# Attention scores of a decoder layer as three products of rounded and remaining parts of q and k

## The chip, the cores and the metric

The kernel runs on one core of one Trainium2 chip. The metric is device time in microseconds (us) of one execution. The engines that matter here are TensorE (PE for its matmuls, PEld for its weight loads), VectorE (DVE) and ScalarE (ACT); each takes its own instructions in the order in which the program lists them. They wait for each other through semaphores. SyncE (SP) and GpSimd (POOL) only start transfers.

## The reference

One decoder layer over 512 tokens of width 1024, float32, with weights drawn at random. What the change touches is the attention in the middle:

```python
h = rms_norm(x, attn_norm)
proj = einsum('bsd,de->bse', h, w_in)            # q, k, v of both groups
mq, mk = rms_norm per head, then rotary          # 8 heads of 64 (block-sparse group)
dq, dk = rms_norm per head, then rotary          # 4 heads of 2 maps of 64 (differential group)
moba_out = softmax(mask(mq @ mk.T * 64**-0.5)) @ mv
a        = softmax(map 0) - lam * softmax(map 1) # same scores, q block by q block
diff_out = rms_norm(a @ dv) * (1 - lambda_init)
x = x + concat(moba_out, diff_out) @ w_out
x = x + (silu(h2 @ w_gate) * (h2 @ w_up)) @ w_down   # h2 = rms_norm(x, ffn_norm)
```

With 512 tokens and blocks of 256 the sparse group is plain causal attention. So every one of the two times eight head maps needs scores q k^T of 512 by 512 below the diagonal.

## The kernel before, in words

The heads are handled as eight pairs (pairs 0 to 3 sparse, 4 to 7 differential; a differential pair is the two maps of one head). The two heads of a pair lie on partitions 0 to 63 and 64 to 127 of every q and k tile. Most products are made of float32 numbers split in two parts: `w_hi` is a copy rounded to the type that PE reads at full rate (ACT writes it), `w_lo` is the remainder (DVE subtracts), and `product` (L1473 to L1475) adds hi·hi, hi·lo and lo·hi. The scores are the exception: `scores` (L1537) multiplies `q_ready` and `k_ready` as float32, one call per head, for one block `qt` of 128 queries against `(qt+1)*128` keys; two calls per block, into the PSUM banks 2 and 3. The trace shows each float32 call as two MATMUL records with a weight load each.

The pairs are software-pipelined. While PE computes the scores, turned probabilities (`turn_p`, L1550) and outputs (`heads_out`, L1567 and L1575) of pair t, it fills the gaps with the 24 projection steps of pair t+1 (`fill`, each step one `product` of 512 columns). The last of them frees `v_evac` on ACT (L608), which copies v out of PSUM bank 0, and the first step of the pair after that waits for this copy. Near the end of pair t, DVE makes q and k of pair t+1 ready: `q_rope` (three operations, the last one L978), `scales` (a chain of small operations and the spread L965), `k_rope` (three operations, the last one L978 again), and `k_norm` (L1002), which needs `spread_k` (L1513) on PE. Then DVE splits a projection weight (`project_lo`, L936) and, in the sparse group, the mixed output (`mix_lo`, L1053). ACT's counterpart of that stretch is `project_hi` (L549), `v_evac`, `mix_hi` (L649).

The next pair then begins on PE with one projection step and `scores(t, 0)`. From there a chain runs through three engines: DVE adds the mask and takes the maximum (`maxima`, first operation L1011), ACT takes the exponentials (`exps`, L622), DVE scales them (`norm`, L1030 and L1031, or L1033 and L1036), PE turns them (L1550). `scores(t, 1)` waits for the exponentials of block 0, since it writes the same banks.

The order on every engine is written out by hand: pairs 1 to 3 and pairs 5 and 6 are hardware loops, pairs 0, 4 and 7 stand on their own. After the attention follow the output projection and the feed-forward part, which the change leaves alone.

Of the kernel before, what the change touches and what calls it, by code (L numbers as in the profile page):

```python
# [40 lines left out]
P = 128  # L41
# [90 lines left out]
def build(nc, x, wt, vec, gain2, lams, ident_in, mask_in, cos_in, sin_in, out):  # L132
    with ExitStack() as ctx:
# [58 lines left out]
        r2 = r1 + 32 * KB  # L192
        VF, _ = place("v_turned", [P, TT, P], F32, r2)
        QF, _ = place("q_ready", [P, SEQ], F32, r2 + 8 * KB)
        KF, _ = place("k_ready", [P, SEQ], F32, r2 + 10 * KB)
        SQQ, _ = place("q_squared", [P, SEQ], F32, r2 + 16 * KB)
        SQK, _ = place("k_squared", [P, SEQ], F32, r2 + 18 * KB)
# [101 lines left out]
        v_turn = sem("v_turned")  # L299
        vf_s = sem("v_turned_ready")  # L300
        sc_s = sem("scores_ready")
        masked = sem("scores_masked")
# [242 lines left out]
        def _(act):  # L545
# [90 lines left out]
            def o_squares(t):  # L636
# [6 lines left out]
                ins.then_inc(o_sq, 1)  # L643

            def mix_hi(t, moba):
# [25 lines left out]
            k_evac(0, False)  # L671
            v_evac(0)
            project_hi(0, 4)


# [10 lines left out]
            pt_copy(0, 2, True)  # L686
            pt_copy(0, 3, True)
            v_evac(1)
            project_hi(1, 4)
            mix_hi(0, True)  # L690

            with act.Fori(1, MOBA_PAIRS) as t:
# [10 lines left out]
                pt_copy(t, 2, True)  # L703
                pt_copy(t, 3, True)
                project_hi(t + 1, 4)
                v_evac(t + 1)
                mix_hi(t, True)
# [11 lines left out]
            pt_copy(4, 2, False)  # L719
            pt_copy(4, 3, False)  # L720
            project_hi(5, 4)
            v_evac(5)

            with act.Fori(MOBA_PAIRS + 1, PAIRS - 1) as t:
# [12 lines left out]
                mix_hi(t - 1, False)  # L737
                pt_copy(t, 3, False)
                project_hi(t + 1, 4)
                v_evac(t + 1)  # L740

# [165 lines left out]
        def _(dve):  # L907
# [72 lines left out]
            def q_rope(p):  # L980
                if from_(p, 1):
                    dve.wait_ge(sc_s, p * 4)
                rope(p, QG, QR, QS, QF, q_ev, q_rot, q_step)

            def k_rope(p):
# [11 lines left out]
            def k_norm(p):  # L997
                dve.wait_ge(kb_s, p + 1)
                dve.wait_ge(k_step, p * 3 + 3)
                if from_(p, 1):  # L1000
                    dve.wait_ge(sc_s, p * 4)
                nc.vector.tensor_tensor(KF[:], KS[:], ps[:, 7], ALU.mult).then_inc(kn_s, 1)  # L1002

            def maxima(t, qt):
# [95 lines left out]
            scales(0)  # L1100
            k_rope(0)
            k_norm(0)
            project_lo(0, 4)
            dve.wait_ge(lam_s, 1)
# [14 lines left out]
            scales(1)  # L1119
            k_rope(1)  # L1120
            project_lo(1, 4)
            k_norm(1)
            mix_lo(0, True)

            with dve.Fori(1, MOBA_PAIRS) as t:
# [12 lines left out]
                scales(t + 1)  # L1138
                k_rope(t + 1)
                k_norm(t + 1)  # L1140
                project_lo(t + 1, 4)
                mix_lo(t, True)
# [13 lines left out]
            scales(5)  # L1156
            k_rope(5)
            k_norm(5)
            project_lo(5, 4)

            with dve.Fori(MOBA_PAIRS + 1, PAIRS - 1) as t:
# [14 lines left out]
                scales(t + 1)  # L1176
                k_rope(t + 1)
                k_norm(t + 1)
                project_lo(t + 1, 4)

# [289 lines left out]
        def _(pe):  # L1470
# [54 lines left out]
            def scores(t, qt):  # L1525


                W = (qt + 1) * P
                qs = slice(qt * P, W)
                if qt == 0:  # L1530
                    pe.wait_ge(q_step, t * 3 + 3)
                    pe.wait_ge(kn_s, t + 1)
                if from_(t, 1) or qt >= 1:
                    pe.wait_ge(ex_s, t * 8 + 2 * qt)
                rows = (slice(0, HEAD), slice(HEAD, P))
                for a in range(2):
                    ins = nc.tensor.matmul(ps[:, 2 + a, 0:W], QF[rows[a], qs], KF[rows[a], 0:W], start=True,  # L1537
                                           stop=True, skip_group_check=True)
                ins.then_inc(sc_s, 1)
# [134 lines left out]
            mean_squares(1)  # L1674
            fill(2)
            heads_out(0, 0, True)
            spread_k(1)
            heads_out(0, 1, True)

            with pe.Fori(1, MOBA_PAIRS) as t:  # L1680
# [42 lines left out]
            turn_p(4, 3, False)  # L1723
            fill(5)
            heads_out(4, 0, False)
            spread_k(5)
            heads_out(4, 1, False)

            with pe.Fori(MOBA_PAIRS + 1, PAIRS - 1) as t:
# [20 lines left out]
                turn_p(t, 3, False)  # L1750
                fill(5)
                heads_out(t, 0, False)
                spread_k(t + 1)
                heads_out(t, 1, False)

# [227 lines left out]
```

## Time and profile before

| what | value |
|---|---|
| three timed runs | 622.35, 622.22, 621.08 us; median 622.22 us |
| the profiled execution | 621.3 us, its span 619.5 us |
| PE busy | 600.8 us (97% of the span) |
| DVE busy | 483.7 us (78%) |
| ACT busy | 311.4 us (50%) |
| chain that ended last | PE 87%, DVE 7%, issue 2%, ACT 2% |
| granted TensorE clock | 1.00 in every stretch from 36 us on, that is 2.4 GHz |

A page of the profile shows one execution. Busy time counts an engine as busy while any of its instructions runs. The chain that ended last is followed back from the last instruction, at each step to what released it; a line with a large share there is one whose cost reaches the end. The attention lies between 36 and 262 us of the span, the feed-forward part from about 296 us on.

### The profile page before, as it was taken

To read this page: it belongs to the slowest core of one execution; us is meant where nothing else is said; L and a number is where in the kernel's file an instruction comes from. 1 tells how busy PE (TensorE), PEld (TensorE's weight loads), DVE (VectorE), ACT (ScalarE), POOL (GpSimd) and SP (SyncE) were. 2 spreads that over 40 slices of the span, in tenths; PEclk is the share of its full clock that TensorE was granted. 3 is DMA by queue.
4 is the path that set the end of the run, shared out by engine and by line. 5 is a ranking of instruction groups with operands and counts; after the bars stand their busy time and mean duration, and the time that the engine had idled before them with its cause. 6 is when DMAs were issued, how large, how long until landed. Compare 5 with 4: busy or idle time off the path is not lost.

```text
span 619.5 us, 10404 instructions
## 1 busy us (share of the span) xinstructions
PE 600.8 (97%) x3774; PEld 515.5 (83%) x3774; DVE 483.7 (78%) x821; ACT 311.4 (50%) x533; POOL 28.1 (5%) x28
## 2 busy tenths in 40 slices
PE   5999999999999889999999999999999999999997
PEld 5867677776777576878999999999999998888886
DVE  3867777787687888678878787788778877999774
ACT  5445546364545454445653644445444555555551
POOL 0000000000000000000000000000000012145200
PEclk9999999999999999999999999999999999999999
DMA  8324040322314051512413422333213449699901
GB/s 306 92 70 129 1 136 17 119 59 77 102 35 137 0 169 68 170 36 95 178 35 136 137 71 85 119 136 130 75 69 136 136 125 260 196 190 204 198 35 68
DMA packets 32953, 70.31 MB, mean 114 GB/s; under 512 B 3344, under 2 KB 3728, under 8 KB 32912
## 3 DMA queue, kind: packets, MB, share of 16 engines
q1 hardware_dynamic: 26896, 58.22, 28.0%
q0 software_dynamic: 6016, 11.54, 10.6%
q8 instruction: 27, 0.44, 0.3%
q14 instruction: 14, 0.11, 0.1%
HBM read 63.45 MB, written 2.10 MB: 106 GB/s over the span
## 4 chain that ended last, share of the span: by engine, by line
PE 87%; DVE 7%; issue 2%; ACT 2%; DMA 1%; SPq 0%; DVEq 0%; ACTq 0%
PE ps L1473 26%; PE ps L1474 25%; PE ps L1475 25%; PE ps L1537 3%; PE ps L1550 2%; PE ps L1505 2%; PE ps L1567 1%; DMA w_raw<-wt 1%; DVE w_lo L954 1%; ACT probs L622 1%; PE ps L1575 1%; DVE w_lo L936 1%; PE ps L1796 1%; DVE residual L1205 0%; DVE small L1014 0%
## 5 line engine op out<-in xcount | busy, mean ns | idle before, releaser
L1473 PE MATMUL ps<-h_sum_parts,w_hi 128*128 128x256 f32 x432 | 120.6, 279 | 0.7 <-ACT q_kept L806 0.7
L1474 PE MATMUL ps<-h_sum_parts,w_hi 128*128 128x256 f32 x432 | 120.9, 280 | 0.0
L1475 PE MATMUL ps<-h_sum_parts,w_lo 128*128 128x256 f32 x432 | 120.5, 279 | 0.0
L1473 PE MATMUL ps<-h_parts,w_hi 128*128 128x512 f32 x192 | 81.2, 423 | 2.7 <-DVE h_parts L1071 2.4
L1473 PEld LDWEIGHTS ps<-h_sum_parts,w_hi 128*128 128x128 f32 x432 | 81.2, 188 | 0.9 <-ACT q_kept L806 0.9
L1474 PEld LDWEIGHTS ps<-h_sum_parts,w_hi 128*128 128x128 f32 x432 | 81.1, 188 | 0.0
L1475 PEld LDWEIGHTS ps<-h_sum_parts,w_lo 128*128 128x128 f32 x432 | 80.8, 187 | 0.0
L1475 PE MATMUL ps<-h_parts,w_lo 128*128 128x512 f32 x192 | 75.4, 393 | 0.0
L1474 PE MATMUL ps<-h_parts,w_hi 128*128 128x512 f32 x192 | 75.0, 391 | 0.0
L622 ACT ACTIVATE probs<-ps,small 128x128 f32<-128x128 f32 (+3 forms) x64 | 39.0, 614 | 51.8 <-DVE small L1017 51.8
L1473 PE MATMUL ps<-w_hi,hidden_parts 128*128 128x512 f32 x154 | 59.9, 389 | 0.0
L1475 PE MATMUL ps<-w_hi,hidden_parts 128*128 128x512 f32 x154 | 59.9, 389 | 0.0
L1474 PE MATMUL ps<-w_lo,hidden_parts 128*128 128x512 f32 x154 | 59.9, 389 | 0.0
L1474 PE MATMUL ps<-h_first_parts,w_hi 128*128 128x256 f32 x192 | 53.8, 280 | 0.0
L1473 PE MATMUL ps<-h_first_parts,w_hi 128*128 128x256 f32 x192 | 53.7, 280 | 0.0
L1475 PE MATMUL ps<-h_first_parts,w_lo 128*128 128x256 f32 x192 | 53.6, 279 | 0.0
L1473 PEld LDWEIGHTS ps<-h_parts,w_hi 128*128 128x128 f32 x192 | 36.2, 189 | 19.8 <-issue 13.7
L954 DVE TENSOR_TENSOR w_lo<-w_raw,w_hi 128x1024 fp32r<-128x1024 f32 x29 | 35.3, 1222 | 16.4 <-ACT w_hi L584 16.4
L1475 PEld LDWEIGHTS ps<-h_parts,w_lo 128*128 128x128 f32 x192 | 36.0, 188 | 8.2
L954 DVE TENSOR_TENSOR w_lo<-w_raw_odd,w_hi 128x1024 fp32r<-128x1024 f32 x25 | 30.5, 1221 | 13.2 <-ACT w_hi L584 13.2
L1474 PEld LDWEIGHTS ps<-h_parts,w_hi 128*128 128x128 f32 x192 | 36.2, 189 | 5.3
L529 POOL DMA_DIRECT2D w_raw_odd<-wt x12 | 14.6, 1214 | 541.3 <-DVE w_lo L1313 541.3
(175 smaller groups left out, 1248.7 us busy)
## 6 DMA issues: line engine op xcount, KB each, us to landing
w_raw<-wt SPq DMA_DIRECT2D x61, 512.0 KB, 4.2
w_raw_odd<-wt SPq DMA_DIRECT2D x24, 512.0 KB, 4.2
w_raw_odd<-wt POOLq DMA_DIRECT2D x12, 512.0 KB, 7.8
down_raw<-wt SPq DMA_DIRECT2D x6, 512.0 KB, 11.0
w_raw<-wt POOLq DMA_DIRECT2D x5, 512.0 KB, 10.2
residual<-x SPq DMA_DIRECT2D x4, 512.0 KB, 5.1
q_rotated<-q_gained SPq DMA_DIRECT2D x32, 64.0 KB, 2.0
k_rotated<-k_gained SPq DMA_DIRECT2D x32, 64.0 KB, 2.0
```

What stands on the lines that cost most here:

```text
L529: pool.dma_start(down_raw("B11", c).rearrange("p (f n) -> p f n", n=SEQ), down_rows(role, c), accum_op=ALU.add).then_inc(tb_added[c], 16)
L622: nc.scalar.activation(PR[qt % 2][:, a, 0:W], ps[:, 2 + a, 0:W], ACT.Exp, bias=NB[:, i:i + 1], scale=RQ[:, i:i + 1], accum_out=SUM[:, i:i ...
L936: nc.vector.tensor_tensor(WL[:, slot], RAW[:, slot], WH[:, slot].bitcast(F32), ALU.subtract).then_inc(w_lo, 1)
L954: nc.vector.tensor_tensor(WL[:, n % SLOTS], product_source(n), WH[:, n % SLOTS].bitcast(F32), ALU.subtract).then_inc(c_lo, 1)
L1473: nc.tensor.matmul(dst, lh, rh, start=start, stop=False, skip_group_check=True)
L1474: nc.tensor.matmul(dst, lh, rl, start=False, stop=False, skip_group_check=True)
L1475: return nc.tensor.matmul(dst, ll, rh, start=False, stop=stop, skip_group_check=True)
L1505: ins = nc.tensor.matmul(ps[:, 7, c:c + 2], SQ[:, tt * P:(tt + 1) * P], IND, start=True, stop=True, skip_group_check=True)
L1537: ins = nc.tensor.matmul(ps[:, 2 + a, 0:W], QF[rows[a], qs], KF[rows[a], 0:W], start=True, stop=True, skip_group_check=True)
L1550: ins = nc.tensor.transpose(ps[:, bank, kt * P:(kt + 1) * P], PR[qt % 2][:, a, kt * P:(kt + 1) * P], ident[:])
L1567: ins = nc.tensor.matmul(ps[rows, 6, qs], VF[:, kt, rows], PT[:, a, kt, qs], start=kt == 0, stop=kt == TT - 1, skip_group_check=True)
L1575: ins = nc.tensor.matmul(ps[:, 6, qs], PT[:, 0, kt, qs], VF[:, kt], start=kt == 0, stop=kt == qt, skip_group_check=True)
```

## The change

`q_ready` and `k_ready` are each split in two: ACT copies a rounded part (`q_hi`, `k_hi`), DVE subtracts it from the whole (`q_lo`, `k_lo`), into two new tiles `q_parts` and `k_parts`. `scores` then makes three products, hi·hi, hi·lo and lo·hi, and issues them for the two heads in turn, six calls per block instead of two. Two of the four new operations per pair stand on ACT, two on DVE. Their places: on ACT `q_hi`, `v_evac`, `project_hi`, `k_hi` follow each other, where `project_hi` and `v_evac` stood (for pairs 0 and 1 `v_evac` stood first before, too; for pair 0 `q_hi` comes behind it). On DVE `q_lo`, `k_norm`, `k_lo`, `project_lo` follow `k_rope`. On PE one projection step moves from ahead of `heads_out` to behind `spread_k`.

```diff
+            def k_hi(p):
+                act.wait_ge(kn_s, p + 1)
+                if from_(p, 1):
+                    act.wait_ge(sc_s, p * 4)
+                nc.scalar.activation(KP[:, 0], KF[:], ACT.Copy).then_inc(kh_s, 1)
...
             k_evac(0, False)
             v_evac(0)
+            q_hi(0)
             project_hi(0, 4)
+            k_hi(0)
...
             pt_copy(0, 3, True)
+            q_hi(1)
             v_evac(1)
             project_hi(1, 4)
+            k_hi(1)
             mix_hi(0, True)
 
             with act.Fori(1, MOBA_PAIRS) as t:
...
                 pt_copy(t, 3, True)
+                q_hi(t + 1)
+                v_evac(t + 1)
                 project_hi(t + 1, 4)
-                v_evac(t + 1)
+                k_hi(t + 1)
                 mix_hi(t, True)
...
+            def k_lo(p):
+                dve.wait_ge(kh_s, p + 1)
+                nc.vector.tensor_tensor(KP[:, 1], KF[:], KP[:, 0].bitcast(F32), ALU.subtract).then_inc(kl_s, 1)
...
             k_rope(1)
+            q_lo(1)
+            k_norm(1)
+            k_lo(1)
             project_lo(1, 4)
-            k_norm(1)
             mix_lo(0, True)
 
             with dve.Fori(1, MOBA_PAIRS) as t:
...
                 k_rope(t + 1)
+                q_lo(t + 1)
                 k_norm(t + 1)
+                k_lo(t + 1)
                 project_lo(t + 1, 4)
                 mix_lo(t, True)
...
                 if qt == 0:
-                    pe.wait_ge(q_step, t * 3 + 3)
-                    pe.wait_ge(kn_s, t + 1)
+                    pe.wait_ge(ql_s, t + 1)
+                    pe.wait_ge(kl_s, t + 1)
                 if from_(t, 1) or qt >= 1:
                     pe.wait_ge(ex_s, t * 8 + 2 * qt)
                 rows = (slice(0, HEAD), slice(HEAD, P))
-                for a in range(2):
-                    ins = nc.tensor.matmul(ps[:, 2 + a, 0:W], QF[rows[a], qs], KF[rows[a], 0:W], start=True,
-                                           stop=True, skip_group_check=True)
+                for n, (i, j) in enumerate(((0, 0), (0, 1), (1, 0))):
+                    for a in range(2):
+                        ins = nc.tensor.matmul(ps[:, 2 + a, 0:W], QP[rows[a], i, qs], KP[rows[a], j, 0:W], start=n == 0,
+                                               stop=n == 2, skip_group_check=True)
                 ins.then_inc(sc_s, 1)
...
                 turn_p(t, 3, True)
-                fill(5)
+                fill(4)
                 heads_out(t, 0, True)
                 spread_k(t + 1)
-                fill(1)
+                fill(2)
                 heads_out(t, 1, True)
```

The loops of pairs 5 and 6 and pair 4 are changed in the same way, without `mix_hi` and `mix_lo` at this place.

On ACT, at the end of the loop of pairs 1 to 3, from the last copy of the turned probabilities on, there stands before (`w_hi` is the rounded weight of a projection two pairs ahead, `v_by_dim` the copy of v):

```order
L632 ACTIVATE probsT<-ps 128x4x128
L549 ACTIVATE w_hi<-w_raw 128x1024
L605 REGISTER_ALU
L608 ACTIVATE v_by_dim<-ps 128x512
L649 ISA
L649 ACTIVATE mixed_parts<-ps 128x512
```

And after the change, at the same place:

```order
L636 ACTIVATE probsT<-ps 128x4x128
L651 REGISTER_ALU
L653 REGISTER_ALU
L654 ACTIVATE q_parts<-q_ready 128x512
L612 ACTIVATE v_by_dim<-ps 128x512
L553 ACTIVATE w_hi<-w_raw 128x1024
L661 ACTIVATE k_parts<-k_ready 128x512
L667 ISA
L667 ACTIVATE mixed_parts<-ps 128x512
```

The weight's copy has moved from ahead of the copy of v to behind it, and the new copy of k stands behind both.

On DVE, at the end of the same loop, from the last step of `k_rope` on, there stands before:

```order
L978 TENSOR_TENSOR k_roped<-k_roped,k_rotated 128x512
L1002 TENSOR_TENSOR k_ready<-k_roped,ps 128x512
L935 REGISTER_ALU
L936 TENSOR_TENSOR w_lo<-w_raw,w_hi 128x1024
L1053 ISA
L1053 TENSOR_TENSOR mixed_parts<-ps,mixed_parts 128x512
```

And after it:

```order
L1006 TENSOR_TENSOR k_roped<-k_roped,k_rotated 128x512
L1015 TENSOR_TENSOR q_parts<-q_ready,q_parts 128x512
L1034 TENSOR_TENSOR k_ready<-k_roped,ps 128x512
L1038 TENSOR_TENSOR k_parts<-k_ready,k_parts 128x512
L963 REGISTER_ALU
L964 TENSOR_TENSOR w_lo<-w_raw,w_hi 128x1024
L1089 ISA
L1089 TENSOR_TENSOR mixed_parts<-ps,mixed_parts 128x512
```

One subtraction now stands ahead of `k_ready`; the other, which waits for ACT's copy of k, stands ahead of the split of the weight and of the mixed output.

On PE, over the end of the loop, from `spread_k` to the scores of block 0, there stands before:

```order
L1513 MATMUL ps<-ident,k_rstd_spread 128x128 x4
L1473 MATMUL ps<-h_parts,w_hi 128x512
L1474 MATMUL ps<-h_parts,w_hi 128x512
L1475 MATMUL ps<-h_parts,w_lo 128x512
L1567 MATMUL ps<-probsT,v_turned 64x256 x2
L1567 MATMUL ps<-probsT,v_turned 64x128 x2
L1680 REGISTER_ALU
L1680 COMPARE_AND_BRANCH
L1473 MATMUL ps<-h_parts,w_hi 128x512
L1474 MATMUL ps<-h_parts,w_hi 128x512
L1475 MATMUL ps<-h_parts,w_lo 128x512
L1537 MATMUL ps<-k_ready,q_ready 128x128 x2
```

And after it, the last eleven rows up to the scores:

```order
L1519 MATMUL ps<-h_parts,w_hi 128x512
L1520 MATMUL ps<-h_parts,w_hi 128x512
L1521 MATMUL ps<-h_parts,w_lo 128x512
L1614 MATMUL ps<-probsT,v_turned 64x256 x2
L1614 MATMUL ps<-probsT,v_turned 64x128 x2
L1728 REGISTER_ALU
L1728 COMPARE_AND_BRANCH
L1519 MATMUL ps<-h_parts,w_hi 128x512
L1520 MATMUL ps<-h_parts,w_hi 128x512
L1521 MATMUL ps<-h_parts,w_lo 128x512
L1584 MATMUL ps<-k_parts,q_parts 128x128 x6
```

The two float32 calls have become six; two projection steps stand between `spread_k` and the last outputs instead of one, and the last of them still ends at the same distance from the scores.

## Rows read from the trace of the kernel before

**Rows 1.** Stretches: length, PE, PEld, DVE, ACT, POOL busy, clock, DMA share, GB/s.

```profile
92.00:120.00 28.00, 28.00 (x149) 19.91 (x148) 20.64 (x49) 14.49 (x34) 0.00 (x0) 1.00 0.24 75
300.00:505.00 205.00, 204.95 (x1741) 204.74 (x1739) 168.02 (x167) 103.42 (x128) 0.00 (x0) 1.00 0.30 101
```

**Rows 2.** Chain that ended last, pieces of pair 2: start, us, what.

```profile
81.52 1.68 PE ps L1505 x16
...
92.22 0.42 PE ps L1537 x4
...
99.12 0.85 PE ps L1537 x4
...
103.38 1.06 PE ps L1537 x4
```

**Rows 3.** Timeline of PE, first 0.2 us of one scores block: start, us, instruction.

```profile
159.29 0.70 PE L1537 MATMUL ps<-k_ready,q_ready 64*128 64x512 f32 x2
```

**Rows 4.** Timeline of PEld, the same block.

```profile
159.29 0.30 PEld L1537 LDWEIGHTS ps<-k_ready,q_ready 64*128 64x128 f32 x4 [0.37 <-issue]
```

**Rows 5.** Timeline of PE, two neighbouring projection matmuls.

```profile
140.17 0.40 PE L1475 MATMUL ps<-h_parts,w_lo 128*128 128x512 f32 x1
140.40 0.39 PE L1473 MATMUL ps<-h_parts,w_hi 128*128 128x512 f32 x1
```

**Rows 6.** Timeline of all engines, from pair 2 to pair 3; brackets: idle before, releaser.

```profile
117.71 0.69 DVE L1002 TENSOR_TENSOR k_ready<-k_roped,ps 128x512 f32<-128x512 f32 x1 [1.88 <-PE ps L1513]
...
118.41 0.60 ACT L608 ACTIVATE v_by_dim<-ps 128x512 f32<-128x512 f32 x1 [4.78 <-PE ps L1475]
...
120.02 0.49 PE L1537 MATMUL ps<-k_ready,q_ready 64*128 64x128 f32 x4
120.09 0.69 DVE L1053 TENSOR_TENSOR mixed_parts<-ps,mixed_parts 128x512 f32 x1 [0.56 <-ACT mixed_parts L649]
...
120.69 0.42 DVE L1011 TENSOR_TENSOR ps<-ps,mask 128x256 f32<-128x256 f32 x1
...
122.78 0.20 ACT L622 ACTIVATION_READ_ACCUMULATOR probs<-ps,small 128x1 f32 x1
...
123.41 0.28 DVE L1031 TENSOR_SCALAR probs<-probs,small 128x128 f32<-128x128 f32 x1
...
123.80 0.44 PE L1550 MATMUL ps<-ident,probs 128*128 128x128 f32 x2
```

**Rows 7.** Timeline of ACT, two weight copies back to back.

```profile
70.70 2.00 ACT L549 ACTIVATE w_hi<-w_raw 128x1024 fp32r<-128x1024 f32 x2
```

**Rows 8.** Timeline of DVE, from pair 0 to pair 1.

```profile
61.55 0.69 DVE L978 TENSOR_TENSOR k_roped<-k_roped,k_rotated 128x512 f32<-128x512 f32 x1
...
64.75 0.43 DVE L1011 TENSOR_TENSOR ps<-ps,mask 128x256 f32<-128x256 f32 x1 [0.18 <-PE ps L1537]
```

**Rows 9.** Timeline of PE and DVE, from pair 4 to pair 5.

```profile
172.98 1.06 PE L1575 MATMUL ps<-v_turned,probsT 128*128 128x128 f32 x8
...
175.21 0.43 DVE L1011 TENSOR_TENSOR ps<-ps,mask 128x256 f32<-128x256 f32 x1 [0.20 <-PE ps L1537]
```

**Rows 10.** Timeline of DVE, from pair 5 to pair 6.

```profile
201.57 0.69 DVE L978 TENSOR_TENSOR k_roped<-k_roped,k_rotated 128x512 f32<-128x512 f32 x1
...
202.96 1.22 DVE L936 TENSOR_TENSOR w_lo<-w_raw,w_hi 128x1024 fp32r<-128x1024 f32 x1
...
204.09 0.43 DVE L1011 TENSOR_TENSOR ps<-ps,mask 128x256 f32<-128x256 f32 x1
```

**Rows 11.** Timeline of DVE, from pair 6 to pair 7.

```profile
230.45 0.69 DVE L978 TENSOR_TENSOR k_roped<-k_roped,k_rotated 128x512 f32<-128x512 f32 x1
...
233.86 0.43 DVE L1011 TENSOR_TENSOR ps<-ps,mask 128x256 f32<-128x256 f32 x1 [0.81 <-PE ps L1537]
```

**Rows 12.** Timeline of ACT and DVE, beginning of pair 0.

```profile
32.87 0.60 ACT L608 ACTIVATE v_by_dim<-ps 128x512 f32<-128x512 f32 x1 [6.12 <-PE ps L1475]
...
37.13 0.43 DVE L1011 TENSOR_TENSOR ps<-ps,mask 128x256 f32<-128x256 f32 x1 [1.43 <-PE ps L1537]
```

More of the change, by code:

```diff
@@ L193, in build @@
         VF, _ = place("v_turned", [P, TT, P], F32, r2)
+        QP, _ = place("q_parts", [P, 2, SEQ], F32R, r2 + 4 * KB)
         QF, _ = place("q_ready", [P, SEQ], F32, r2 + 8 * KB)
         KF, _ = place("k_ready", [P, SEQ], F32, r2 + 10 * KB)
+        KP, _ = place("k_parts", [P, 2, SEQ], F32R, r2 + 12 * KB)
         SQQ, _ = place("q_squared", [P, SEQ], F32, r2 + 16 * KB)
@@ L300, in build @@
         vf_s = sem("v_turned_ready")
+        qh_s, ql_s = sem("q_hi_ready"), sem("q_lo_ready")
+        kh_s, kl_s = sem("k_hi_ready"), sem("k_lo_ready")
         sc_s = sem("scores_ready")
@@ L643, in o_squares, with q_hi @@
                 ins.then_inc(o_sq, 1)
+            def q_hi(p):
+                act.wait_ge(q_step, p * 3 + 3)
+                if from_(p, 1):
+                    act.wait_ge(sc_s, p * 4)
+                nc.scalar.activation(QP[:, 0], QF[:], ACT.Copy).then_inc(qh_s, 1)
+            def k_hi(p):
+                act.wait_ge(kn_s, p + 1)
+                if from_(p, 1):
+                    act.wait_ge(sc_s, p * 4)
+                nc.scalar.activation(KP[:, 0], KF[:], ACT.Copy).then_inc(kh_s, 1)
             def mix_hi(t, moba):
@@ L720, in _ @@
             pt_copy(4, 3, False)
+            q_hi(5)
+            v_evac(5)
             project_hi(5, 4)
-            v_evac(5)
+            k_hi(5)
             with act.Fori(MOBA_PAIRS + 1, PAIRS - 1) as t:
@@ L738, in _ @@
                 pt_copy(t, 3, False)
+                q_hi(t + 1)
+                v_evac(t + 1)
                 project_hi(t + 1, 4)
-                v_evac(t + 1)
+                k_hi(t + 1)
             project_hi(8, 2)
@@ L981, in q_rope, with q_lo @@
                 if from_(p, 1):
-                    dve.wait_ge(sc_s, p * 4)
+                    dve.wait_ge(qh_s, p)
                 rope(p, QG, QR, QS, QF, q_ev, q_rot, q_step)
+            def q_lo(p):
+                dve.wait_ge(qh_s, p + 1)
+                nc.vector.tensor_tensor(QP[:, 1], QF[:], QP[:, 0].bitcast(F32), ALU.subtract).then_inc(ql_s, 1)
             def k_rope(p):
@@ L1000, in k_norm @@
                 if from_(p, 1):
-                    dve.wait_ge(sc_s, p * 4)
+                    dve.wait_ge(kh_s, p)
                 nc.vector.tensor_tensor(KF[:], KS[:], ps[:, 7], ALU.mult).then_inc(kn_s, 1)
+            def k_lo(p):
+                dve.wait_ge(kh_s, p + 1)
+                nc.vector.tensor_tensor(KP[:, 1], KF[:], KP[:, 0].bitcast(F32), ALU.subtract).then_inc(kl_s, 1)
             def maxima(t, qt):
@@ L1101, in _ @@
             k_rope(0)
+            q_lo(0)
             k_norm(0)
+            k_lo(0)
             project_lo(0, 4)
@@ L1157, in _ @@
             k_rope(5)
+            q_lo(5)
             k_norm(5)
+            k_lo(5)
             project_lo(5, 4)
@@ L1177, in _ @@
                 k_rope(t + 1)
+                q_lo(t + 1)
                 k_norm(t + 1)
+                k_lo(t + 1)
                 project_lo(t + 1, 4)
@@ L1674, in _ @@
             mean_squares(1)
-            fill(2)
+            fill(1)
             heads_out(0, 0, True)
             spread_k(1)
+            fill(1)
             heads_out(0, 1, True)
@@ L1723, in _ @@
             turn_p(4, 3, False)
-            fill(5)
+            fill(4)
             heads_out(4, 0, False)
             spread_k(5)
+            fill(1)
             heads_out(4, 1, False)
@@ L1750, in _ @@
                 turn_p(t, 3, False)
-                fill(5)
+                fill(4)
                 heads_out(t, 0, False)
                 spread_k(t + 1)
+                fill(1)
                 heads_out(t, 1, False)
```

## The prediction

> **What bounds the kernel now.** I read the stretches first, then the chain that ended last, then the timelines of the seven places where one pair hands over to the next. In the stretch of pair 2, PE is busy 28.00 of 28.00 us, DVE 20.64 and ACT 14.49 [rows 1]; the reader is to see there that time taken from PE is gained and time in which PE waits is lost, one for one, while the two other engines have room on average. The averages hide the handovers. At the one from pair 2 to 3 [rows 6] four things lie close together: PE reaches the scores of block 0 at 120.02; DVE starts the mask (L1011) at 120.69; the exponentials of block 0 end at 122.98 (122.78 + 0.20) and the scaling of the probabilities at 123.69 (123.41 + 0.28), and PE turns these at 123.80. So that chain has at most 0.1 us to spare: whatever delays L1011 by more delays PE. ACT, beside it, stands idle for 4.78 us until the last projection step of PE lets it copy v (L608, 118.41), and DVE 1.88 us ahead of `k_ready`.
>
> **The scores themselves.** The four float32 records of a block take 0.42, 0.85 and 1.06 us for 128, 384 and 512 keys [rows 2], so 0.21 us fixed plus 0.213 us per 128 keys. Two matmuls are under way within the first 0.2 us of a block [rows 3]; I read these as the two heads, whose operands lie on different partitions, and a block as two rounds of 0.107 us per 128 keys, the heads side by side. The new form is three rounds of the rounded type. Its rate for all 128 rows is 0.23 us for 512 columns [rows 5] and 204.95 / 1741 = 0.118 us for 256 [rows 1]; 384 lies between, 0.17. For 128 columns no row has it; the weight load sets a floor, 1.68 / 16 = 0.105 us in the mean-square matmuls of 2 columns [rows 2]. That no row has the rounded type on 64 rows is the unknown here. Low end: as fast, and nothing of the fixed 0.21 us left. High end: the rate of float32, where one product costs 0.213 us per 128 keys, which would make 0.21 + 3 × 0.85 = 2.77 us of the 1.06. I take the full rate with the fixed part kept, since the type does run at full rate in the neighbouring instructions. Then 512 keys take 0.21 + 3 × 0.23 = 0.90 (0.16 less), 384 keys 0.21 + 3 × 0.17 = 0.72 (0.13 less), 256 keys 0.56, 128 keys 0.53. The last two don't count, since what follows them waits for something else (below). Gain: 0.29 us per pair, 2.3 us for eight; at the low end 0.42 more per pair, 3.4 us.
>
> The Trainium skill (TensorE: Matmul & The Clock Gate, Part 3, The mechanism) says that a weight load overlaps a matmul in flight only where the row groups differ. Here all four loads of a block, two per row group, begin and end within 0.30 us [rows 4], while its matmuls last 1.06. So the trace goes against the rule, and I keep its consequence as a rival.
>
> **The four new operations.** `q_hi` falls into ACT's 4.78 us and `q_lo` into DVE's 1.88 us: nothing in pairs 1 to 3. `k_hi` is not hidden. It stands behind `project_hi`, and that now behind `v_evac`, which can't start before 118.41, because the last projection step keeps its distance from the scores. Copies on ACT follow each other 0.10 us before the recorded end (two of 1.05 us take 2.00, [rows 7]). So: `v_evac` 118.41, `project_hi` 118.91, `k_hi` 119.86 to 120.46 (0.60 as L608), `k_lo` on DVE from 120.50 to 121.19, the scores of block 0 at about 121.3 where PE stands ready at 120.02.
>
> That wait is not the whole price. Queued behind `k_lo` on DVE are `project_lo` and `mix_lo`, which now come ahead of L1011. A 512-column operation lets the next start after 0.60 (120.09 to 120.69, [rows 6]), the split after 1.13 (202.96 to 204.09, [rows 10]). L1011 starts at 120.50 + 0.60 + 1.13 + 0.60 = 122.83 instead of 120.69: 2.14 later, 2.05 with the 0.1 to spare. The scores of block 0 end at 121.9 and are hidden by it. Nothing gives the delay back, as PE has no other idle time in the pair. Nobody else waits: the late weight split serves the ninth projection step of the next pair; the load that refills its buffer stands in SP's queue behind the next pair's rotations; `mix_hi`, queued behind `k_hi`, has until the next outputs.
>
> The other handovers, with the same steps:
> - pair 0: `v_evac` 32.87 [rows 12], `q_hi` ends 33.97, `q_lo`, `k_norm` to 35.29, `k_hi` to 35.93, `k_lo` 35.97, L1011 37.70 for 37.13: 0.57.
> - 0 to 1: `k_rope`'s last step at 61.55, `q_lo` 62.15, `k_norm` 62.75 to 63.44, `k_hi` to 64.08, `k_lo` 64.12, L1011 66.45 for 64.75 [rows 8]: 1.70.
> - 4 to 5: the last projection step now ends as the second outputs start, 172.98 [rows 9]; `v_evac` about 173.15, `k_hi` 174.60, `k_lo` 175.24, L1011 (no `mix_lo` here) 176.97 for 175.21: 1.76.
> - 5 to 6: `q_lo` 202.17, `k_norm` 202.77 to 203.46, `k_hi` to 204.10, `k_lo` 204.14, L1011 205.87 for 204.09 [rows 10]: 1.78.
> - 6 to 7: the same from 230.45: L1011 234.75 for 233.86 [rows 11]: 0.89.
>
> **Sum.** 0.57 + 1.70 + 3 × 2.05 + 1.76 + 1.78 + 0.89 = 12.85, less 2.3: 10.5 us. The profiled execution took 621.3 us, which gives 631.8. It lies 0.9 below the median of the runs (622.22), inside their spread of 1.3; I add half of that: 632.3.
>
> **Rivals.**
> 1. The heads do not run side by side in the new form: six rounds. 384 keys take 0.21 + 6 × 0.17 = 1.23, 512 take 1.59, so 0.91 more per pair than before instead of 0.29 less, and 256 keys (0.91) end 0.2 behind the probabilities: 1.4 × 8 = 11 us more, 643. Against it: rows 3 show the pair side by side, and the new order alternates the heads. 7%.
> 2. Each round waits for its weights, the skill's rule told above. Its price is two more loads of 0.105 us per block: 0.93 and 1.11 us, 0.13 more than before instead of 0.29 less, 0.42 × 8 = 3.4 us: 635.7. For it: the 0.21 us fixed. Against it: rows 4. 7%.
> 3. The handover is covered and the products alone decide: faster. The place is `k_lo`; the price per pair is 0 instead of about 2, and 621.3 + 0.45 − 2.3 = 619.5 remains. It decides from the point where `k_lo` ends before 119.9 and the split behind it before 120.7, so 1.3 and 2.1 us sooner than I have it. For it: ACT and DVE are idle for a quarter of the stretch and more. Against it: ACT takes its instructions in order, and the 4.78 us ended by PE's last step show that `v_evac` can't come sooner. 5%.
>
> **Chances and range.** The forecast has 81%. Its own bounds are 3.4 us below for faster rounds, and 0.3 us per handover either way, some 2 us. The range from 628.5 to 637.5 holds this and rival 2; left out are rivals 1 and 3 and the tails, under 2 in 10. A measurement of this kernel tells no change from one of 0.2%, 1.2 us. Faster 0.04 (rival 3), same 0.01, slower 0.95.
>
> **What would show it.** In the changed kernel, PE should stand idle ahead of the scores of block 0 of pairs 1 to 6, released by DVE's subtraction into `k_parts`, about 1.3 us in the sparse loop, and again ahead of block 1, released by the exponentials; ACT's copy into `k_parts` should start where the weight's copy ends; L1011 should follow `mix_lo` without a gap; a sparse pair should take 29.8 us instead of 28.0; a block of 512 keys some 0.9 us. The prediction is wrong if PE waits nowhere for `k_parts`, or if a block of 512 keys takes over 1.06 us.

## The result: 633.95 us, 1.85% slower, and the profile after

The changed kernel takes 633.95 us (median of 4 runs, 632.04 to 634.56) against 622.29 for the kernel before: ratio 1.0185, 95% interval 1.0157 to 1.0213. That is 1.65 us above the forecast of 632.3 and inside its range. The profiled execution took 632.04 us, span 630.2.

In the rows below L1584 is the scores (before L1537), L1047 the mask (L1011), L553 and L964 the weight's copy and split (L549, L936), L612 the copy of v (L608), L1089 the mixed output's subtraction (L1053), L1519 to L1521 the projection (L1473 to L1475), L626 the exponentials. From the page: busy time of the engines, the granted clock in 40 slices, and the share of each engine in the chain that ended last.

```profile
PE 601.9 (96%) x3838; PEld 522.1 (83%) x3838; DVE 492.7 (78%) x837; ACT 319.5 (51%) x549; POOL 28.1 (4%) x28
PEclk9999999999989899999999999999999999999999
PE 81%; DVE 10%; ACT 3%; issue 3%; DMA 2%; SPq 0%; DVEq 0%; ACTq 0%
```

The waits of PE ahead of the scores (total us, times, longest) show two that follow one another: for the subtraction on k, and then, ahead of block 1, for the exponentials of block 0. A seventh wait ahead of block 0, 1.21 us in pair 4, stands in the list as "issue".

```profile
PE ps L1584 <- DVE k_parts L1038: 7.7, 6, 1.7
PE ps L1584 <- ACT probs L626: 3.8, 7, 1.1
```

The handover from pair 2 to 3, which answers to [rows 6]:

```profile
121.11 0.60 ACT L612 ACTIVATE v_by_dim<-ps 128x512 f32<-128x512 f32 x1 [5.23 <-PE ps L1521]
121.60 1.05 ACT L553 ACTIVATE w_hi<-w_raw 128x1024 fp32r<-128x1024 f32 x1
...
122.55 0.62 ACT L661 ACTIVATE k_parts<-k_ready 128x512 fp32r<-128x512 f32 x1
...
123.20 0.69 DVE L1038 TENSOR_TENSOR k_parts<-k_ready,k_parts 128x512 fp32r<-128x512 f32 x1 [2.80 <-ACT k_parts L661]
123.81 1.22 DVE L964 TENSOR_TENSOR w_lo<-w_raw,w_hi 128x1024 fp32r<-128x1024 f32 x1
124.14 0.55 PE L1584 MATMUL ps<-k_parts,q_parts 64*128 64x128 f32 x6 [1.35 <-DVE k_parts L1038]
...
124.95 0.68 DVE L1089 TENSOR_TENSOR mixed_parts<-ps,mixed_parts 128x512 f32 x1
...
125.55 0.42 DVE L1047 TENSOR_TENSOR ps<-ps,mask 128x256 f32<-128x256 f32 x1
...
127.89 0.62 PE L1584 MATMUL ps<-k_parts,q_parts 64*128 64x256 f32 x6 [0.47 <-ACT probs L626]
```

Read it from the bottom. Block 1 waits 0.47 us for the exponentials; these follow the mask; the mask starts where L1089 lets it, and that stands behind the split and the subtraction on k. This one waited 2.80 us for ACT's copy, which began when `v_by_dim` and the weight's copy were done. PE stood idle 1.35 us ahead of block 0.

The scores of pair 2 in the chain, which answer to [rows 2]: 256, 384 and 512 keys.

```profile
98.28 0.62 PE ps L1584 x6
...
102.10 0.72 PE ps L1584 x6
...
106.21 0.89 PE ps L1584 x6
```

The larger blocks are shorter than the 0.85 and 1.06 us of before. Block 1 (256 keys) is shorter too: its records took 0.62 us above (127.89) and before

```profile
123.16 0.70 PE L1537 MATMUL ps<-k_ready,q_ready 64*128 64x256 f32 x4
```

Only block 0 is longer, 0.55 us for 0.49.

What was not in the forecast stands in the granted clock (the column before the last two): around the handover from 4 to 5, and behind it and behind the one from 5 to 6.

```profile
178.00:182.00 4.00, 3.13 (x21) 2.47 (x19) 2.94 (x5) 2.54 (x4) 0.00 (x0) 1.00 0.07 29
184.00:186.00 2.00, 2.00 (x8) 1.47 (x6) 0.69 (x4) 0.99 (x4) 0.00 (x0) 0.50 0.00 0
215.00:217.00 2.00, 2.00 (x8) 1.51 (x6) 0.69 (x4) 0.99 (x4) 0.00 (x0) 0.50 0.00 0
```

The clock went from 2.4 to 1.2 GHz twice, each time after PE had waited ahead of the scores (1.36 us ahead of those at 182.49, 1.72 ahead of those at 213.45). In the chain a projection matmul then takes 0.43 us, where [rows 5] have one every 0.23.

```profile
182.49 0.55 PE ps L1584 x6
...
185.00 0.43 PE ps L1519
```

The profiled run of before has no such stretch once PE is at work.

Compared start by start (each start in the changed kernel less the same one in the kernel before, counted from the first instruction, less the shift the pair came in with), the delay of the mask was 0.28 us in pair 0, then 1.72, 2.16, 2.17, 2.17, 1.83, 1.81 and 0.92 at the seven handovers; that of block 1, which is what reached PE, 0.28, 1.44, 2.04, 2.03, 2.17, 2.40, 2.60 and 0.90, in sum 13.86. From block 1 to the next handover 0.30 to 0.57 us of each pair came back, 3.09 in all: 13.86 − 3.09 = 10.77, the difference of the two spans. Where a handover is said below to cost so much from pair to pair, its slip, this is the growth of that difference from the end of one pair (the last turn of its probabilities) to the end of the next.

The 0.28 of pair 0 needs a correction. The copy of v from which its chain sets out came at 32.87 before [rows 12], and in the changed kernel 0.33 us earlier:

```profile
32.54 0.60 ACT L612 ACTIVATE v_by_dim<-ps 128x512 f32<-128x512 f32 x1 [6.12 <-PE ps L1521]
...
37.42 0.43 DVE L1047 TENSOR_TENSOR ps<-ps,mask 128x256 f32<-128x256 f32 x1
```

Nearly all of that lead stands already at PE's first projection matmul (13.77 for 14.08), ahead of everything that was changed. From the copy of v to the mask it is 4.88 us for 4.26, so 0.62 more.

### The profile page after: what moved, and what is told of

Its sections match the earlier page's. It is cut to its first block, busy times and chain, and to the rows that moved or that the text cites. A ratio compares the mean times of both kernels' runs of the same rounds, so it can differ in the third digit from the quotient of the medians.

```text
span 630.2 us, 10568 instructions
## 1 busy us (share of the span) xinstructions
PE 601.9 (96%) x3838; PEld 522.1 (83%) x3838; DVE 492.7 (78%) x837; ACT 319.5 (51%) x549; POOL 28.1 (4%) x28
## 4 chain that ended last, share of the span: by engine, by line
PE 81%; DVE 10%; ACT 3%; issue 3%; DMA 2%; SPq 0%; DVEq 0%; ACTq 0%
PE ps L1519 24%; PE ps L1521 24%; PE ps L1520 24%; PE ps L1584 3%; PE ps L1597 2%; DMA w_raw<-wt 2%; PE ps L1551 2%; DVE w_lo L964 1%; ACT k_parts L661 1%; PE ps L1614 1%; DVE w_lo L982 1%; DVE small L1050 1%; ACT probs L626 1%; DVE h_parts L976 1%; PE ps L1846 1%
## 5 line engine op out<-in xcount | busy, mean ns | idle before, releaser
L1519 PE MATMUL ps<-h_sum_parts,w_hi 128*128 128x256 f32 x432 | 120.6, 279 | 0.7 <-ACT q_kept L834 0.7
L1521 PE MATMUL ps<-h_sum_parts,w_lo 128*128 128x256 f32 x432 | 120.8, 280 | 0.0
L1519 PE MATMUL ps<-h_parts,w_hi 128*128 128x512 f32 x192 | 82.1, 427 | 2.7 <-DVE h_parts L1107 2.3
L1519 PEld LDWEIGHTS ps<-h_sum_parts,w_hi 128*128 128x128 f32 x432 | 80.9, 187 | 0.9 <-ACT q_kept L834 0.9
L1521 PEld LDWEIGHTS ps<-h_sum_parts,w_lo 128*128 128x128 f32 x432 | 81.0, 188 | 0.0
L1521 PE MATMUL ps<-h_parts,w_lo 128*128 128x512 f32 x192 | 76.3, 397 | 0.0
L1520 PE MATMUL ps<-h_parts,w_hi 128*128 128x512 f32 x192 | 75.9, 395 | 0.0
L626 ACT ACTIVATE probs<-ps,small 128x128 f32<-128x128 f32 (+3 forms) x64 | 39.0, 614 | 45.5 <-DVE small L1053 45.5
L1519 PE MATMUL ps<-w_hi,hidden_parts 128*128 128x512 f32 x154 | 59.9, 389 | 0.0
L1521 PE MATMUL ps<-w_hi,hidden_parts 128*128 128x512 f32 x154 | 59.9, 389 | 0.0
L1519 PE MATMUL ps<-h_first_parts,w_hi 128*128 128x256 f32 x192 | 53.7, 280 | 0.0
L1521 PE MATMUL ps<-h_first_parts,w_lo 128*128 128x256 f32 x192 | 53.7, 280 | 0.0
L1519 PEld LDWEIGHTS ps<-h_parts,w_hi 128*128 128x128 f32 x192 | 36.6, 191 | 14.5 <-issue 8.5
L1521 PEld LDWEIGHTS ps<-h_parts,w_lo 128*128 128x128 f32 x192 | 36.5, 190 | 8.2
```

What stands on the lines that cost most here:

```text
L626: nc.scalar.activation(PR[qt % 2][:, a, 0:W], ps[:, 2 + a, 0:W], ACT.Exp, bias=NB[:, i:i + 1], scale=RQ[:, i:i + 1], accum_out=SUM[:, i:i ...
L1519: nc.tensor.matmul(dst, lh, rh, start=start, stop=False, skip_group_check=True)
L1520: nc.tensor.matmul(dst, lh, rl, start=False, stop=False, skip_group_check=True)
L1521: return nc.tensor.matmul(dst, ll, rh, start=False, stop=stop, skip_group_check=True)
```

## Experiments

**The place of the copy of k.** Theory: PE's wait is the queue on ACT and DVE. Rival: products or clock are the cost.

```diff
                 q_hi(t + 1)
-                v_evac(t + 1)
                 project_hi(t + 1, 4)
                 k_hi(t + 1)
+                v_evac(t + 1)
```

> Made from the changed kernel: ScalarE takes the rounded copy of k ahead of v_by_dim for pairs 1 to 7, so that the copy no longer stands behind the eviction and the two weight copies. Theory (the wait of TensorE ahead of scores block 0 is the queue on ScalarE and VectorE in front of the subtraction on k): at the three handovers of the sparse loop the subtraction on k ends about 1.3 us earlier, at or ahead of the time TensorE gets there; the period falls from 29.6 to about 27.7 us, 4 to 5 gains about 1.2 us, 0 to 1 and 5 to 6 little; sum about -7.4 us, 626 us. Rival (the three score products, or the lower clock by itself, cost the time): the copy's place changes under 1 us, 633 us or more.

Measured: 630.29 us, 1.0141 [1.0116, 1.0166]. The same handover:

```profile
121.64 0.63 ACT L661 ACTIVATE k_parts<-k_ready 128x512 fp32r<-128x512 f32 x1 [3.60 <-DVE k_ready L1034]
122.30 0.69 DVE L1038 TENSOR_TENSOR k_parts<-k_ready,k_parts 128x512 fp32r<-128x512 f32 x1 [0.70 <-ACT k_parts L661]
...
123.92 0.55 PE L1584 MATMUL ps<-k_parts,q_parts 64*128 64x128 f32 x6
```

In the sparse loop the theory holds: no wait ahead of block 0, and a period (start of one pair's block 0 to the next) of 27.55 us instead of 29.6, so 2.05 less, which is the prediction's term. But the run gained 2.7 us (by the ratios) to 3.7 (by the medians), not 7.4. From 5 to 6 one sees why:

```profile
208.39 0.63 ACT L661 ACTIVATE k_parts<-k_ready 128x512 fp32r<-128x512 f32 x1 [4.19 <-DVE k_ready L1034]
208.92 0.58 ACT L612 ACTIVATE v_by_dim<-ps 128x512 f32<-128x512 f32 x1
...
209.65 0.60 PE L1519 MATMUL ps<-h_parts,w_hi 128*128 128x512 f32 x1 [2.20 <-ACT v_by_dim L612]
```

Outside the sparse loop the next projection step needs the bank that `v_by_dim` is copied from, and PE now waited for that copy: 6.3 us at four places (the wait list's total; 0.3 of it, in pair 0, was there before), behind two of them at half the clock. The wait had been exchanged for another. My expectation had put no price on the late copy of v.

**The products without the splits.** The remaining parts are left out: all three products take the same rounded q and k.

```diff
-        QF, _ = place("q_ready", [P, SEQ], F32, r2 + 8 * KB)
-        KF, _ = place("k_ready", [P, SEQ], F32, r2 + 10 * KB)
+        QF, _ = place("q_ready", [P, SEQ], F32R, r2 + 8 * KB)
+        KF, _ = place("k_ready", [P, SEQ], F32R, r2 + 10 * KB)
...
-                for a in range(2):
-                    ins = nc.tensor.matmul(ps[:, 2 + a, 0:W], QF[rows[a], qs], KF[rows[a], 0:W], start=True,
-                                           stop=True, skip_group_check=True)
+                for n in range(3):
+                    for a in range(2):
+                        ins = nc.tensor.matmul(ps[:, 2 + a, 0:W], QF[rows[a], qs], KF[rows[a], 0:W], start=n == 0,
+                                               stop=n == 2, skip_group_check=True)
```

> Made from the kernel before: q and k are written rounded, and each score block is three products of these same two tiles with the heads alternating; there is no copy and no subtraction, so the remaining parts are left out and two of the three products repeat the first. Theory (the products are cheaper than the float32 matmuls and all of the loss is the handover): blocks of 384 and 512 keys fall from 0.85 and 1.06 us to 0.72 and 0.90 us, 128 and 256 lose about 0.1 us each, sum of a pair -0.29 us, 620 us (619 to 621), and no stretch behind 10 us at the lower clock. Rival (the products themselves cost time): not below 622.3 us.

Measured: 619.16 us, 0.996 [0.9945, 0.9975], 2.1 us (medians) to 2.5 us (ratio) faster than before. Blocks of 384 and 512 keys in its chain:

```profile
72.07 0.72 PE ps L1538 x6
...
76.17 0.89 PE ps L1538 x5
```

From pair 0 to the end the start-by-start difference to before falls from 0.90 to −1.17, 0.30 per pair. The theory holds, its size too: block 0 takes 0.06 us more, and the others 0.08, 0.13 and 0.17 less (records of 0.55, 0.62, 0.79 and 0.96 us for 0.49, 0.70, 0.92 and 1.13). (Ahead of the 0.90 lies a stretch at half the clock at 15 us, which runs of the kernel before show in their mean clock as well; see the last section.)

**The splits without the products.** Scores in float32 from q and k themselves, splits and waits kept. DVE, which overwrites q and k, waits again for the scores of the pair before, as in the kernel before (two lines not shown here):

```diff
-                for n, (i, j) in enumerate(((0, 0), (0, 1), (1, 0))):
-                    for a in range(2):
-                        ins = nc.tensor.matmul(ps[:, 2 + a, 0:W], QP[rows[a], i, qs], KP[rows[a], j, 0:W], start=n == 0,
-                                               stop=n == 2, skip_group_check=True)
+                for a in range(2):
+                    ins = nc.tensor.matmul(ps[:, 2 + a, 0:W], QF[rows[a], qs], KF[rows[a], 0:W], start=True,
+                                           stop=True, skip_group_check=True)
```

> Made from the changed kernel: the scores are float32 products of q and k themselves again, while both copies, both subtractions and TensorE's wait for them stay. Theory (the products gain 0.29 us a pair, the handover costs the rest): 8 x 0.29 = 2.3 us slower than the changed kernel, 636.3 us, with the same waits ahead of scores block 0. Rival (the products cost time): faster than the changed kernel, under 633 us.

Measured: 634.66 us, 1.0207 [1.0189, 1.0225]. The medians are only 0.7 apart, since its runs had fewer stretches at half the clock. At equal mean clock (0.995) it took 635.43, the changed kernel 632.04 to 633.38: 2.0 to 3.4 more (on another chip), the theory's direction and size. Its chain has 0.85 and 1.06 us again:

```profile
105.89 0.85 PE ps L1584 x4
...
110.14 1.06 PE ps L1584 x4
```

From the first mask on, the starts of pairs 2 to 4 keep their distance to those of before to 0.13 us, and from pair to pair in the sparse loop they slip by 2.11, 2.05 and 2.20: the handover by itself.

**The order of the heads.**

```diff
-                for n, (i, j) in enumerate(((0, 0), (0, 1), (1, 0))):
-                    for a in range(2):
+                for a in range(2):
+                    for n, (i, j) in enumerate(((0, 0), (0, 1), (1, 0))):
```

> Made from the changed kernel: the loop over the two heads goes outside the loop over the three products, so that the three products of one head are issued ahead of those of the other. Theory (matmuls of the two heads run side by side only when they are issued next to each other): six rounds in a row instead of three, a block of 512 keys goes from 0.90 to about 1.4 us or more, some 9.6 us more in all, about 643 us. Rival (TensorE brings the two heads together whatever the order of issue): the same as the changed kernel, 633 to 634.5 us.

Measured: 633.16 us, 1.0178 [1.0157, 1.02]: no difference; my theory fell. A block of 512 keys here, and below it in the changed kernel:

```profile
107.32 0.97 PE L1584 MATMUL ps<-k_parts,q_parts 64*128 64x512 f32 x6
```

```profile
106.14 0.96 PE L1584 MATMUL ps<-k_parts,q_parts 64*128 64x512 f32 x6
```

The records lie in pairs as before. The heads run side by side though the program names them one after the other. Whether TensorE pairs them or the compiled program is sorted, the trace can't tell.

This run shows one thing more. Its waits ahead of block 0 are those of the changed kernel (1.73, 1.35, 1.35, 1.21, 1.36 and 1.71 us in pairs 1 to 6), but its falls of the clock lie elsewhere: behind 1 to 2 and behind 2 to 3, and none behind 4 to 5 and 5 to 6.

```profile
96.00:98.00 2.00, 2.00 (x7) 1.45 (x6) 1.15 (x4) 0.56 (x3) 0.00 (x0) 0.50 0.00 0
126.50:128.50 2.00, 2.00 (x7) 1.44 (x6) 1.25 (x4) 0.47 (x3) 0.00 (x0) 0.50 0.00 0
184.00:190.00 6.00, 4.47 (x28) 3.38 (x29) 4.55 (x12) 1.93 (x7) 0.00 (x0) 1.00 0.00 0
215.00:221.00 6.00, 5.06 (x31) 3.82 (x32) 4.55 (x12) 1.93 (x9) 0.00 (x0) 1.00 0.00 0
```

From pair to pair the two sparse handovers with a fall cost 2.72 and 2.71 us, where the changed kernel lost 1.73 without one; 4 to 5 and 5 to 6, without a fall, cost 1.54 and 1.56, where the changed kernel lost 2.09 with one.

**The evictions behind the subtraction.** Theory: of the 2.05 us about 0.8 are the split and the mixed output between the subtraction and the mask.

```diff
                 k_lo(t + 1)
-                project_lo(t + 1, 4)
-                mix_lo(t, True)
...
+                project_lo(t, 4)
+                mix_lo(t - 1, True)
```

(the added lines stand at the head of the next pair, the first behind its first mask, the other behind the scaling of v.)

> Made from the changed kernel: VectorE takes the two evictions that stood behind the subtractions (the weight fraction's and the mix's) only behind the first mask of the next pair, so that the mask stands directly behind the subtraction on k and v_scale. Theory (the delay is TensorE's wait for the subtraction on k and, behind it, the late mask): the mask comes about 0.8 us earlier at 0 to 1 and at each sparse handover, 0.2 us at 4 to 5 and 5 to 6: about -3.6 us, 630.3 us. Rival (the wait for the subtraction is all that counts; the mask is not what the rest of the pair waits for): no change, 633 to 634.5 us.

Measured: 631.94 us, 1.0177 [1.0154, 1.02], beside the changed kernel's own 1.0185 no clear difference. The trace says otherwise:

```profile
124.43 0.55 PE L1584 MATMUL ps<-k_parts,q_parts 64*128 64x128 f32 x6 [1.35 <-DVE k_parts L1038]
125.02 0.43 DVE L1047 TENSOR_TENSOR ps<-ps,mask 128x256 f32<-128x256 f32 x1 [0.83 <-PE ps L1584]
...
126.15 1.23 DVE L964 TENSOR_TENSOR w_lo<-w_raw,w_hi 128x1024 fp32r<-128x1024 f32 x1
```

The mask now follows block 0 by 0.6 us instead of 1.4, and a sparse handover costs 1.05 us instead of 1.77 (mean of the three slips from pair to pair). PE's wait of 1.35 us ahead of block 0 has stayed. Two of its four runs took 633.4 and 633.6 at a mean clock of 0.989, so falls of the clock may have hidden part of it; at 0.995 it took 630.25, the changed kernel 632.04 to 633.38. Undecided by this run's times alone.

**PE busy in the wait.** Are the falls of the clock due to the idle time? Five float32 products of the identity stand ahead of the wait. They write a bank of the scores, so PE's wait for the exponentials moves ahead of them:

```diff
+                if from_(t, 1) or qt >= 1:
+                    pe.wait_ge(ex_s, t * 8 + 2 * qt)
                 if qt == 0:
+                    if from_(t, 1):
+                        for _ in range(5):
+                            nc.tensor.matmul(ps[:, 2, 0:P], ident[:], ident[:], start=True, stop=True,
+                                             skip_group_check=True)
                     pe.wait_ge(ql_s, t + 1)
                     pe.wait_ge(kl_s, t + 1)
-                if from_(t, 1) or qt >= 1:
-                    pe.wait_ge(ex_s, t * 8 + 2 * qt)
```

> Made from the changed kernel: TensorE does five small float32 products of the identity just ahead of its wait for the subtraction on k, from pair 1 on (into a bank that the scores then overwrite). Theory (the granted clock falls behind the longer waits at 4 to 5 and 5 to 6, and each fall costs about 0.9 us): with the idle time cut the granted clock reads 1.00 throughout, and the time is 631 us. Rival (the falls have another cause, or cost nothing): falls as before, 633.4 us or more.

Measured: 631.71 us, 1.0161 [1.0141, 1.0181]. At the handover from 4 to 5, and the stretch behind it:

```profile
183.14 1.27 PE L1581 MATMUL ps<-ident 128*128 128x128 f32 x10
184.57 0.55 PE L1588 MATMUL ps<-k_parts,q_parts 64*128 64x128 f32 x6 [0.15 <-DVE k_parts L1038]
```

```profile
184.00:190.00 6.00, 4.89 (x32) 3.62 (x31) 4.55 (x12) 1.93 (x7) 0.00 (x0) 1.00 0.00 0
```

No fall behind any handover in its trace (the profiled run had the early one, at 15 us), and three of five runs read 1.00 and took 631.48 to 631.71. From pair to pair 4 to 5 and 5 to 6 cost 1.55 each instead of 2.09: 0.54 us per fall, as in the run with the heads in the other order (1.54 and 1.56), which has no added products. The added products aren't free everywhere: at 6 to 7, where PE comes late anyway, this kernel loses 1.16 us, the changed one 0.49. Without falls, the changed kernel would so be near 631.6 − 0.67 = 630.9, an estimate.

**The changed kernel again, and the last two edits together.**

> The changed kernel once more, for its spread and its granted clock beside e8. From the runs so far: 632.0 to 634.6 us, the time following the mean granted clock (0.995 near 632 to 633.4, 0.989 near 634.5). If the falls of the clock are chance, other values turn up; if each handover wait can bring one, no run is above 0.995.

> Made from the changed kernel: both the five small float32 products ahead of TensorE's wait and the two evictions of VectorE behind the first mask of the next pair. Theory (the late mask costs 0.75 us at each sparse handover, 0.6 at 0 to 1, 0.2 at 4 to 5 and 5 to 6, as the trace of the evictions' own experiment has it, and that run's median hid it behind falls of the clock): granted clock 1.00 but for an early fall, and 631.6 - 3.2 = 628.4 us. Rival (the mask is not what the pair waits for): 631.6 us.

Measured on one chip, where the kernel before took 622.73: the changed kernel 634.65, 1.0173 [1.015, 1.0196]; both edits 629.59, 1.0113 [1.0097, 1.0128]. The latter had a mean clock of 1.00 in two runs (628.68 and 629.11, for 628.4 expected), so the late mask does cost time, which falls of the clock had hidden: 2.7 us against the 631.6 of the run with the products in the wait alone. That was another chip, on which the kernel before took 1.2 us less at that clock, so the difference is rather larger than 2.7; the intervals of the two ratios (1.0097 to 1.0128, and 1.0141 to 1.0181) don't meet. The changed kernel's five runs took 634.65, 635.30 and 634.75 at a clock of 0.989, 632.61 at 0.995 and 631.46 at 0.997: how many falls come differs from run to run of the same kernel. Its profiled run had four: early, behind 1 to 2 (the wait and the stretch stand here), behind 4 to 5 and behind 5 to 6.

```profile
95.92 0.55 PE L1584 MATMUL ps<-k_parts,q_parts 64*128 64x128 f32 x6 [1.35 <-DVE k_parts L1038]
```

```profile
97.50:99.50 2.00, 2.00 (x9) 1.61 (x7) 0.85 (x3) 0.87 (x4) 0.00 (x0) 0.50 0.00 0
```

The fall in the sparse loop made that pair's slip 2.68 us instead of 1.74.

**A version that keeps the gain.** Block 0 stays float32 from q and k, so that nothing waits for the splits there; the subtractions stand behind the first mask of their own pair, where DVE waits for ACT anyway, and PE's projection steps around the outputs are spread as in the kernel before. (DVE also waits for block 0 of the pair before, now a reader of q and k, ahead of overwriting them.)

```diff
-                v_evac(t + 1)
                 project_hi(t + 1, 4)
-                k_hi(t + 1)
+                v_evac(t + 1)
                 mix_hi(t, True)
+                k_hi(t + 1)
...
                 maxima(t, 0)
+                q_lo(t)
+                k_lo(t)
...
                 if qt == 0:
+                    pe.wait_ge(q_step, t * 3 + 3)
+                    pe.wait_ge(kn_s, t + 1)
+                if qt == 1:
                     pe.wait_ge(ql_s, t + 1)
                     pe.wait_ge(kl_s, t + 1)
...
+                if qt == 0:
+                    for a in range(2):
+                        ins = nc.tensor.matmul(ps[:, 2 + a, 0:W], QF[rows[a], qs], KF[rows[a], 0:W], start=True,
+                                               stop=True, skip_group_check=True)
-                for n, (i, j) in enumerate(((0, 0), (0, 1), (1, 0))):
+                for n, (i, j) in enumerate(((0, 0), (0, 1), (1, 0)) if qt else ()):
```

> Made from the changed kernel: block 0 of the scores (128 keys) is a float32 product of q and k themselves, so that TensorE waits for q and k as in the kernel before; blocks 1 to 3 are the three products. The copy of k is taken behind v_by_dim and the weight copies, and the two subtractions stand behind the first mask of their own pair, where VectorE waits for ScalarE anyway. Theory (the products gain about 0.3 us a pair and the whole loss is the wait ahead of block 0): the handovers are those of the kernel before, about 2.3 us less than it, 620 us, with no fall of the clock. Rival (the splits only move their delay to block 1, or the products cost time): 623 us or more.

Measured: 620.22 us (12 runs), 0.9971 [0.9959, 0.9983]: 1.8 us faster than before by the ratio (0.9 by the medians), 2.2% faster than the changed kernel. At a mean clock of 1.00 it took 618.77 to 619.36, the kernel before 620.86 to 621.44. The handover from 2 to 3 (L1589 is block 0, L1593 block 1, L1049 the mask):

```profile
120.30 0.62 ACT L661 ACTIVATE k_parts<-k_ready 128x512 fp32r<-128x512 f32 x1
120.51 0.49 PE L1589 MATMUL ps<-k_ready,q_ready 64*128 64x128 f32 x4
...
121.19 0.42 DVE L1049 TENSOR_TENSOR ps<-ps,mask 128x256 f32<-128x256 f32 x1
...
122.88 0.68 DVE L1040 TENSOR_TENSOR k_parts<-k_ready,k_parts 128x512 fp32r<-128x512 f32 x1
...
123.81 0.62 PE L1593 MATMUL ps<-k_parts,q_parts 64*128 64x256 f32 x6
```

PE comes to block 0 without a wait, as in [rows 6], and the mask follows 0.68 us later, as there (0.67). The subtractions now lie between the mask and block 1. The trace has no stretch at half the clock but the early one. The rival is not wholly out: PE now waits ahead of block 1 for the subtraction.

```profile
PE ps L1593 <- DVE k_parts L1040: 3.6, 6, 0.9
```

From pair 2 on block 1 comes 0.15 to 0.29 us later than before, counted from the end of the pair ahead. That price is small enough: from pair to pair this kernel gains 0.21 to 0.28 us, with the products alone it was 0.21 to 0.31.

## Why the prediction was right, point by point

**The score products.** Forecast 0.90 and 0.72 us for 512 and 384 keys; 0.89 and 0.72 measured. The rounded type runs on 64 rows at its full rate (the last two rounds of a block of 512 keys begin 0.23 us apart, as in [rows 5]), so the 2.77 us named as the high end, to which the forecast gave no chance of its own, is out, and so are rivals 1 and 2. The gain of 0.29 us a pair came as 0.30 in the run with products alone, by two small errors that cancel: 256 keys were left out of the count, since "what follows them waits for something else", but gain 0.08, and 128 keys lose 0.06. Where the late mask hides block 0, as in the changed kernel, the 0.06 doesn't count. The Trainium skill's rule (TensorE: Matmul & The Clock Gate, Part 3, The mechanism) that a weight load overlaps a matmul in flight only where the row groups differ was rival 2. The trace doesn't agree with it: the 0.93 and 1.11 us of that rival don't appear.

**The wait for the subtraction on k.** Forecast 1.3 us in the sparse loop, 1.35 measured; there ACT's copy starts where the weight's copy lets it go; PE stands idle ahead of block 0 of pairs 1 to 6, as forecast (1.72, 1.35, 1.35, 1.21, 1.36 and 1.72 us), and 0.25 in pair 0. Not all of it is new: in the kernel before PE waited there for `k_ready`, 1.32 us in pair 1 and 0.72 in pair 6. A sparse pair took 29.6 us (29.8 forecast). Taking the copy out of that queue removed 2.05 us per sparse handover, exactly the term: this is shown, not argued.

**The late mask.** The mask was forecast 0.57, 1.70, 3 × 2.14, 1.76, 1.78 and 0.89 us late, and came 0.62 (counted from the copy of v), 1.72, 2.16, 2.17, 2.17, 1.83, 1.81 and 0.92 late: each agrees to 0.07 us. That the price is the mask's lateness, and not PE's wait alone, is shown by the trace with the evictions moved (1.05 for 1.77 us) and, in time, by the run that moves them with PE kept busy. The same trace shows the wait's own part: what is left of a sparse handover, 1.05 us and the 0.31 that the products give back, is the 1.35 that PE still waits. One handover was mis-sized. At 0 to 1 the mask came 1.72 later, but block 1 only 1.44: there were some 0.3 us to spare, and I had taken the 0.1 of the sparse loop or none.

**What was missing.** The step "the sum is the handovers less the products" left out the granted clock. I knew that the new idle time of PE would be there and priced it as idle time only. Behind it the clock can fall to half, at 0.54 us a time from 4 to 5 and from 5 to 6, and 0.94 in the sparse loop (2.68 − 1.74). In the profiled run the two falls make 1.1 us; without them it would lie at 632.04 − 1.1 = 630.9 us, 0.9 below the 631.8 that I had for a profiled run. Of these 0.9 us, 0.33 is the earlier start of that run, which the change has no part in, 0.26 the slack at 0 to 1, and 0.5 what the scores give back beyond the 2.3 counted (2.78 from block 1 on in the run with products alone); some 0.2 at the other handovers goes the other way. The median of the four runs lies higher than the profiled run because two of them had more falls: their mean clock was 0.989, which in the second profiled run went with four. So the 10.5 us came out at 10.8 in the profiled run by luck, by errors that nearly cancel, and more falls put the median 1.65 us above the forecast.

**Rival 3** (the handover is covered) was rightly put low for this order of instructions. The last experiment shows what it needs: not that the splits end 1.3 us sooner, but that block 0 doesn't ask for them. With the copy of k first it held in the sparse loop alone.

## What to carry to other kernels

A new operation on an engine that is idle a quarter of the time can still cost its full delay: price it from the place in that engine's queue where its input comes ready, and follow what is queued behind it to the next instruction that the bound engine waits for. Before adding a stage between producer and consumer, look for the part of the consumer that can do without it; here only the first of four blocks was in a hurry. An edit that takes one wait away moves a copy behind another: ask whose buffer the displaced copy frees.

## What the runs showed of the hardware

A wait of PE was sometimes followed by a stretch at 1.2 instead of 2.4 GHz and sometimes not: the profiled run of the changed kernel had one behind 1.36 us and one of two waits of 1.72 us, and none behind its three sparse handovers (1.35, 1.35, 1.21); its second profiled run had one there. The run with the heads in the other order had two there (1.35, 1.35) and none behind the 1.73, 1.36 and 1.71 of 0 to 1, 4 to 5 and 5 to 6. The profiled run of the kernel before had none behind its wait of 1.32 us at 0 to 1. So the length of the wait doesn't tell whether a fall follows; what does is open. With PE kept busy through the waits there was none behind a handover in two traces, and none of the nine runs of those two kernels had a mean clock under 0.997; the nine of the changed kernel had 0.989 to 0.997.

The kernel before can have such falls too, by its mean clock: its runs beside the first seven experiments took 620.77 to 621.44 at a mean clock of 1.00 and 622.3 to 623.36 at 0.997. It was not caught in a trace of that kernel; in the seven traces above that show an early fall, the half clock began at 14 to 15 us, while the kernel begins. A difference of 1.5 us between two runs of this kernel can be that alone, so comparisons here are best made at equal mean clock.
